# Expert slots of 96 tokens with five further slots, in place of 128 tokens with three

## The diff under test

A slot takes 96 tokens. Where tokens lie along partitions, the expert's operations use 96 of the 128; where they lie along columns, 96 of each 128. The stationary operand of the expert matmuls has 96 columns in place of 128, with the same 512 streaming columns. An expert may now need up to two further slots (more than 96, more than 192 tokens), so the table of overflows has 16 entries in place of 8, and five further slots may be used in place of three.

```diff
-EXTRA = 3
+CAP = 96
+EXTRA = 5
 SLOTS = NE + EXTRA + 1
+OVER = T // CAP
...
-        pick = sb("pick", [128, NB, 128], f32r)
+        pick = sb("pick", [128, NB, CAP], f32r)
...
+        def slots_of(v):
+
+            return v.rearrange("p (k t) -> p k t", t=128)[:, :, 0:CAP]
...
-                pool.indirect_dma_start(ar(A_ROWS, D), None, rows_d, bass.IndirectOffsetOnAxis(ap=place_in[:, :], axis=0))\
+                pool.indirect_dma_start(arena[0:CAP, A_ROWS:A_ROWS + D], None, rows_d, bass.IndirectOffsetOnAxis(ap=place_in[0:CAP, :], axis=0))\
...
-                nc.scalar.activation(ar(A_SG, EXP_F), pairs[0][:, 0:EXP_F], ACT.Silu).then_inc(S["gu_silu"], 1)
+                nc.scalar.activation(arena[0:CAP, A_SG:A_SG + EXP_F], pairs[0][0:CAP, 0:EXP_F], ACT.Silu).then_inc(S["gu_silu"], 1)
...
-                nc.scalar.activation(hid_hi[:, :], pairs[1][:, 0:EXP_F], ACT.Copy).then_inc(S["hid_hi_done"], 1)
+                nc.scalar.activation(slots_of(hid_hi[:, :]), slots_of(pairs[1][:, 0:EXP_F]), ACT.Copy).then_inc(S["hid_hi_done"], 1)
...
-                            ins = split_mm(pairs[0][:, g * EXP_F:(g + 1) * EXP_F], (hxh[:, a:a + 128], hxl[:, a:a + 128]),
+                            ins = split_mm(pairs[0][0:CAP, g * EXP_F:(g + 1) * EXP_F], (hxh[:, a:a + CAP], hxl[:, a:a + CAP]),
                                            (w[0][:, k, :], w[1][:, k, :]), kh == 0 and k == 0, kh == 1 and k == 3)
...
-                    ins = pe.transpose(pairs[1][:, k * 128:(k + 1) * 128], ar(A_HID + k * 128, 128), C("ident"))
+                    ins = pe.transpose(pairs[1][:, k * 128:k * 128 + CAP], arena[0:CAP, A_HID + k * 128:A_HID + (k + 1) * 128],
+                                       ident_cap)
...
-                            ins = split_mm(aux[:, half * 512:(half + 1) * 512], (hid_hi[:, o:o + 128], hid_lo[:, o:o + 128]),
+                            ins = split_mm(aux[0:CAP, half * 512:(half + 1) * 512], (hid_hi[:, o:o + CAP], hid_lo[:, o:o + CAP]),
                                            (w[0][:, 2 * k + half, :], w[1][:, 2 * k + half, :]),
                                            s == 0 and q == 0 and k == 0, s == EXP_STEPS - 1 and q == 1 and k == 1)
...
-            link(nc.vector.tensor_scalar(over, aux[:, 528:536], 128.0, None, ALU.is_gt))
+            for u in range(OVER):
+                link(nc.vector.tensor_scalar(over.rearrange("p (e u) -> p e u", u=OVER)[:, :, u:u + 1], aux[:, 528:536].unsqueeze(2),
+                                             float(CAP * (u + 1)), None, ALU.is_gt))
...
                 link(nc.vector.tensor_copy(cum[:, 0:1], over[:, 0:1]))
-                for e in range(1, 8):
+                for e in range(1, 8 * OVER):
                     link(nc.vector.tensor_tensor(cum[:, e:e + 1], cum[:, e - 1:e], over[:, e:e + 1], ALU.add))
...
-                link(nc.vector.tensor_tensor(tmp, comb_t[:, :, 0:8].unsqueeze(2).broadcast_to([128, 2, EXTRA, 8]), sel4, ALU.mult))
+                for b in range(NB):
+                    for u in range(OVER):
+                        ins = nc.vector.tensor_tensor(tmp[:, b, :, :].rearrange("p r (e u) -> p r e u", u=OVER)[:, :, :, u],
+                                                      comb_t[:, b, 0:8].unsqueeze(1).broadcast_to([128, EXTRA, 8]),
+                                                      sel.rearrange("p r (e u) -> p r e u", u=OVER)[:, :, :, u], ALU.mult)
+                link(ins)
...
-                        nc.vector.tensor_scalar(ar(A_PICKS + (c * NB + b) * 128, 128), C("iota"), pos_t[:, b, c:c + 1], None,
+                        nc.vector.tensor_scalar(ar(A_PICKS + (c * NB + b) * CAP, CAP), C("iota")[:, 0:CAP], pos_t[:, b, c:c + 1], None,
                                                 ALU.is_equal).then_inc(S["picks_done"], 1)
...
                     if first and 1 <= s <= 3:
-                        some_picks(4 * s - 4, 4 * s)
+                        some_picks(5 * s - 5, min(5 * s, SLOTS))
```

More of the change, by code:

```diff
@@ L91 @@
                ("swap", 128), ("cosq", 256), ("sinq", 256), ("cosi", 256), ("sini", 256), ("iota", 128),
-               ("invcnt", 64), ("far", 256), ("causal", 128), ("rev8", 8), ("iota8", 8), ("rep4", 128), ("place", 4)):
+               ("invcnt", 64), ("far", 256), ("causal", 128), ("rev8", 8), ("iota16", 16), ("back16", 16), ("rep4", 128), ("place", 4)):
     CONSTS[_n] = (_c, _w)
@@ L108 @@
 A_CUM = A_MISC + 400
-A_END = A_CUM + 256
+A_TAB = A_CUM + 256
+A_END = A_TAB + 400
 A_RAW = 0
@@ L507, in fetch @@
             def fetch(j):
-                nc.gpsimd.tensor_copy(place_in[:, :], place[:, bass.ds(j, 1)]).then_inc(S["place_in_set"], 1)
+                nc.gpsimd.tensor_copy(place_in[0:CAP, :], place[0:CAP, bass.ds(j, 1)]).then_inc(S["place_in_set"], 1)
                 pool.wait_ge(S["place_in_set"], j)
                 pool.sem_inc(pool_ready, 1)
-                pool.indirect_dma_start(ar(A_ROWS, D), None, rows_d, bass.IndirectOffsetOnAxis(ap=place_in[:, :], axis=0))\
+                pool.indirect_dma_start(arena[0:CAP, A_ROWS:A_ROWS + D], None, rows_d, bass.IndirectOffsetOnAxis(ap=place_in[0:CAP, :], axis=0))\
                     .then_inc(rows_in, 16)
             def put(j):
-                nc.gpsimd.tensor_copy(place_out[:, :], place[:, bass.ds(j, 1)]).then_inc(S["place_out_set"], 1)
+                nc.gpsimd.tensor_copy(place_out[0:CAP, :], place[0:CAP, bass.ds(j, 1)]).then_inc(S["place_out_set"], 1)
                 pool.wait_ge(S["place_out_set"], j + 1)
@@ L520, in put @@
                 pool.sem_inc(pool_ready, 1)
-                pool.indirect_dma_start(sum_d, bass.IndirectOffsetOnAxis(ap=place_out[:, :], axis=0), ar(A_OUT, D), None,
+                pool.indirect_dma_start(sum_d, bass.IndirectOffsetOnAxis(ap=place_out[0:CAP, :], axis=0), arena[0:CAP, A_OUT:A_OUT + D], None,
                                         compute_op=ALU.add).then_inc(sums_added, 16)
@@ L915, in hx_hi @@
                 act.wait_ge(S["gathered"], j + 1)
-                nc.scalar.activation(hT_hi[:, 0:4, :].rearrange("p k t -> p (k t)"), aux[:, 1024:2048], ACT.Copy)\
+                nc.scalar.activation(slots_of(hT_hi[:, 0:4, :].rearrange("p k t -> p (k t)")), slots_of(aux[:, 1024:2048]), ACT.Copy)\
                    .then_inc(S["hx_hi_done"], 1)
@@ L957, in output_hi @@
                 o = half * 512
-                nc.scalar.activation(hT_hi[:, 4 + 2 * half:6 + 2 * half, :].rearrange("p k t -> p (k t)"), aux[:, o:o + 512], ACT.Copy)\
+                nc.scalar.activation(hT_hi[0:CAP, 4 + 2 * half:6 + 2 * half, :].rearrange("p k t -> p (k t)"), aux[0:CAP, o:o + 512], ACT.Copy)\
                    .then_inc(S["oe_hi_done"], 1)
@@ L962, in _ @@
                 act.wait_ge(*((S["gathered"], 1) if h else (S["gathered_half"], 1)))
-                nc.scalar.activation(hT_hi[:, 2 * h:2 * h + 2, :].rearrange("p k t -> p (k t)"),
-                                     aux[:, 1024 + h * 512:1536 + h * 512], ACT.Copy)\
+                nc.scalar.activation(slots_of(hT_hi[:, 2 * h:2 * h + 2, :].rearrange("p k t -> p (k t)")),
+                                     slots_of(aux[:, 1024 + h * 512:1536 + h * 512]), ACT.Copy)\
                    .then_inc(S["hx_hi_done"] if h else S["hx_hi_half"], 1)
@@ L1455, in gather_first @@
                         for n, src in enumerate((act_lo, act_hi)):
-                            ins = pe.matmul(aux[:, 1024 + k * 128:1024 + (k + 1) * 128], src[:, b * D + k * 128:b * D + (k + 1) * 128],
+                            ins = pe.matmul(aux[:, 1024 + k * 128:1024 + k * 128 + CAP], src[:, b * D + k * 128:b * D + (k + 1) * 128],
                                             pick[:, b, :], start=(b == 0 and n == 0), stop=(b == 1 and n == 1))
@@ L1467, in index_slots @@
                     for b in range(NB):
-                        ins = pe.matmul(aux[:, 1024 + 3 * c:1027 + 3 * c], ar(A_PICKS + (c * NB + b) * 128, 128),
-                                        ar(A_SCORE + 240 + (b * SLOTS + c) * 3, 3), start=(b == 0), stop=(b == 1))
+                        ins = pe.matmul(aux[0:CAP, 1024 + 3 * c:1027 + 3 * c], ar(A_PICKS + (c * NB + b) * CAP, CAP),
+                                        ar(A_TAB + 200 + (b * SLOTS + c) * 3, 3), start=(b == 0), stop=(b == 1))
                 ins.then_inc(S["indexed_slots"], 1)
@@ L1474, in turn_rows @@
                 for k in range(KT):
-                    ins = pe.transpose(aux[:, 1024 + k * 128:1024 + (k + 1) * 128], ar(A_ROWS + k * 128, 128), C("ident"))
+                    ins = pe.transpose(aux[:, 1024 + k * 128:1024 + k * 128 + CAP], arena[0:CAP, A_ROWS + k * 128:A_ROWS + (k + 1) * 128],
+                                       ident_cap)
                 ins.then_inc(S["gathered"], 1)
@@ L1518, in turn_pick @@
                 for b in range(NB):
-                    ins = pe.matmul(pairs[0][:, b * 128:(b + 1) * 128], pick[:, b, :], ident_r[:, :], start=True, stop=True)
```

(72 more changed lines are left out.)

4 lines of the change are left out of this document (2 added, 2 removed).

## What the kernel has to compute

```python
D_MODEL = 1024
SEQ = 256
N_EXPERTS = 8
TOP_K = 2
D_FF_EXPERT = 3584

def swiglu(h, wg, wu, wd):
    return (jax.nn.silu(h @ wg) * (h @ wu)) @ wd

def moe_swiglu(h, router, wg, wu, wd):
    logits = (h @ router).astype(jnp.float32)
    top_val, top_idx = lax.top_k(logits, TOP_K)
    probs = jax.nn.softmax(top_val, axis=-1)
    combine = jnp.einsum('bske,bsk->bse', jax.nn.one_hot(top_idx, N_EXPERTS, dtype=jnp.float32), probs)
    out = jnp.zeros(h.shape, jnp.float32)
    for e in range(N_EXPERTS):
        out = out + combine[..., e:e + 1] * swiglu(h, wg[e], wu[e], wd[e]).astype(jnp.float32)
    return out.astype(h.dtype)
```

## The kernel as it stood

| | |
|---|---|
| median of three runs | 1787.57 us (1786.13 to 1788.45) |
| span of the profiled execution | 1784.6 us |
| TensorE busy (matmul) | 1740.4 us, 98% |
| TensorE weight load busy (overlaps the matmuls) | 1472.8 us, 83% |
| VectorE busy | 1485.7 us, 83% |
| ScalarE busy | 1148.2 us, 64% |
| DMA, mean over the span | 280 GB/s |
| chain that ended last | PE 78%, DVE 15%, ACT 4%, issue 2% |
| matmuls into `aux` of the down product, each of its three kinds | 448, of 512 columns |

### Profiler output for the unedited kernel

The page is one execution under the profiler, slowest core; times in us unless marked ns, Lnnn a source line. Parts: engine busy times, 40 slices in busy tenths (PEclk is TensorE's granted clock), DMA queues, the critical chain, the costliest instruction groups (busy, mean ns, idle before and its releaser), DMA issues.

```text
span 1784.6 us, 25322 instructions
## 1 busy us (share of the span) xinstructions
PE 1740.4 (98%) x9235; PEld 1472.8 (83%) x9235; DVE 1485.7 (83%) x1503; ACT 1148.2 (64%) x997; POOL 83.4 (5%) x99
## 2 busy tenths in 40 slices
PE   8999999999999989999999999999999999999997
PEld 8987777999999867777888888888888888888886
DVE  7998886544479988868879889898898898988987
ACT  5466664434354667646767777777777777777775
POOL 0200000000002000000010000000000000000000
PEclk9999999999999999999999999999999999999999
DMA  7644546655256445468989999999999999999994
GB/s 258 209 163 143 167 142 218 209 189 186 82 172 197 166 142 166 142 237 311 369 311 367 394 375 381 394 361 390 383 370 395 375 376 395 358 395 379 372 395 173
DMA packets 243720, 499.96 MB, mean 280 GB/s; under 512 B 20608, under 2 KB 53392, under 8 KB 243520
## 3 DMA queue, kind: packets, MB, share of 16 engines
q1 hardware_dynamic: 237648, 479.66, 74.7%
q0 software_dynamic: 6000, 19.34, 3.7%
HBM read 488.96 MB, written 7.88 MB: 278 GB/s over the span
## 4 chain that ended last, share of the span: by engine, by line
PE 78%; DVE 15%; ACT 4%; issue 2%; DMA 0%; SPq 0%; DVEq 0%; ACTq 0%
PE pair L1005 55%; PE aux L1005 20%; DVE lo_ring L1583 5%; PE pair L1498 1%; ACT hi_ring L562 1%; DVE arena L1701 1%; DVE arena L1827 1%; DVE arena L1841 1%; DVE small L1840 0%; DVE arena L1871 0%; PE aux L1475 0%; DVE mrg L1806 0%; DVE arena L1772 0%; DMA raw_ring<-in_w_in 0%; PE aux L1468 0%
## 5 line engine op out<-in xcount | busy, mean ns | idle before, releaser
L1583 DVE TENSOR_TENSOR lo_ring<-raw_ring,hi_ring 128x2048 fp32r<-128x2048 f32 (+1 forms) x275 | 621.3, 2262 | 114.9 <-ACT hi_ring L562 113.4
L562 ACT ACTIVATE hi_ring<-raw_ring 128x2048 fp32r<-128x2048 f32 (+1 forms) x275 | 520.7, 1895 | 239.2 <-PE pair L1005 164.6
L1583 DVE TENSOR_TENSOR lo_ring<-arena,hi_ring 128x2048 fp32r<-128x2048 f32 x183 | 418.3, 2289 | 76.1 <-ACT hi_ring L562 75.5
L1005 PE MATMUL pair<-lo_ring,hT_hi 128*128 128x512 f32 x1152 | 457.5, 397 | 6.1 <-DVE lo_ring L1583 4.4
L1005 PE MATMUL pair<-hi_ring,hT_hi 128*128 128x512 f32 x1152 | 449.1, 390 | 0.0
L1005 PE MATMUL pair<-hi_ring,hT_lo 128*128 128x512 f32 x1152 | 448.8, 390 | 0.0
L562 ACT ACTIVATE hi_ring<-arena 128x2048 fp32r<-128x2048 f32 x183 | 351.1, 1923 | 138.0 <-PE pair L1005 72.8
L1005 PEld LDWEIGHTS pair<-lo_ring,hT_hi 128*128 128x128 f32 x1152 | 216.3, 188 | 56.4 <-DVE lo_ring L1583 6.4
L1005 PEld LDWEIGHTS pair<-hi_ring,hT_hi 128*128 128x128 f32 x1152 | 216.2, 188 | 46.2
L1005 PEld LDWEIGHTS pair<-hi_ring,hT_lo 128*128 128x128 f32 x1152 | 216.5, 188 | 42.2
L1005 PE MATMUL pair<-hT_lo,hi_ring 128*128 128x256 f32 (+1 forms) x848 | 240.3, 283 | 3.5 <-DVE hT_lo L1624 3.5
(11 more groups left out here) (323 smaller groups left out, 1663.2 us busy)
## 6 DMA issues: line engine op xcount, KB each, us to landing
raw_ring<-in_mu SPq DMA_DIRECT2D x222, 512.0 KB, 5.9
arena<-in_mg SPq DMA_DIRECT2D x220, 512.0 KB, 6.1
raw_ring<-in_w_in SPq DMA_DIRECT2D x120, 512.0 KB, 4.4
arena<-in_md SPq DMA_DIRECT2D x114, 512.0 KB, 6.0
raw_ring<-in_md SPq DMA_DIRECT2D x110, 512.0 KB
raw_ring<-in_w_br SPq DMA_DIRECT2D x32, 512.0 KB, 4.4
raw_ring<-in_w_out SPq DMA_DIRECT2D x16, 512.0 KB, 4.7
raw_ring<-in_fg SPq DMA_DIRECT2D x12, 512.0 KB, 6.5
```

The costliest lines, as they stand in the source:

```text
L562: nc.scalar.activation(hi_ring[:, h, 0:cols], raw(slot)[:, 0:cols], ACT.Copy).then_inc(hi_ready, 1)
L1005: ins = pe.matmul(out, l, r, start=first and n == 0, stop=last and n == 2, skip_group_check=True)
L1583: nc.vector.tensor_tensor(lo_ring[:, h, 0:cols], raw(slot)[:, 0:cols], hi_ring[:, h, 0:cols].bitcast(f32), ALU.subtract).then_inc(lo_ready, 1)
```

## Timing with the edit

About level: a run takes 0.28% more time than it did.

The kernel after takes 1792.95 us (median of ten runs, 1790.61 to 1794.43) against 1787.19 us before, a ratio of 1.0028 with a 95% interval of 1.0020 to 1.0036: slower, by 5.8 us as the medians stand and by 5.0 us as the ratio does. Its profiled execution has a span of 1790.6 us, 6.0 us longer than before. Eight slots run in both kernels (448 down matmuls of each kind), so no further slot was used.

The account below looks back on a forecast made before the run. The prediction took TensorE's matmuls to set the pace in the expert stage. From 1787.6 us it took 9 us for quicker matmuls and added 2 us for table work: about 1780.5 us, range 1773 to 1787 us.

Parts of the forecast that it names:

- The pace of the expert matmuls: Expert stage: 96 stationary columns instead of 128 save 2.2 ns on each of 4032 matmuls, 9 us off the path.
- The table: First expert, VectorE nearly full: longer running sum, small operations and picks add about 3 us, 2 us reaching TensorE.
- The narrower copies and transposes: Expert steps: a few tenths of a us saved per step on engines not setting the pace, counted as nothing.
- DMA and splitting: Steady expert steps: panels, DMA bytes and splitting unchanged; TensorE never waits for them, even at a pace 1% higher.
- TensorE's matmuls set the steps: Expert stage: the chain of waits runs through TensorE's matmuls alone, about 227 ns each, one step taking 16.8 us.
- the ninth slot: Expert stage: over 96 tokens for one expert runs seven more steps, about 1898 us; chance one in twelve.
- Its milder one: Expert stage: pace does not depend on 32 columns, only table work is left, 1790 us; no change overall 0.21.

## Review

### Why the prediction was wrong

It forecast 1780.5 us (1773 to 1787), faster; the kernel took 1792.95 us, slower.

**The pace of the expert matmuls: the wrong sign, and the main cause.** The prediction took 9 us off because it expected 96 stationary columns to bring a matmul 2.2 ns earlier than 128. It cost time instead. With only the expert matmuls narrowed in the kernel before, the time went from 1787.39 to 1798.15 us, 10.8 us more; the matmul pace in the chain went from 227.4 to 230.0 ns, at the same granted clock of 1.00 and with no wait in front. The other way round, 128 columns put back into the changed kernel took it from 1792.95 to 1785.79 us, 7.2 us less. The failing step is the carrying over of one reading: in the mixer, where 256 columns stream, 48 stationary columns run 5.6 ns quicker than 128. In the expert stage, where 512 stream and the weights are the streamed operand, no narrower width ran quicker than 128. The table gives the time and the stretch of 49 steps from the first gather of a next expert's tokens to the last; the rows of 112, 64 and 48 columns are one run each, and the kernels of 64 and 48 leave out the results of a slot's further tokens. The stretch is the fairer measure, because the executions at 64 and 48 columns, like the one at 128, reached the expert stage 3.0, 1.6 and 1.5 us later than the one at 96:

| stationary columns (kernel after otherwise) | first to last gather, us | time, us |
|---|---|---|
| 128 | 825.7 | 1785.79 |
| 112 | 831.1 | 1790.39 |
| 96 (the change) | 833.3 | 1792.95 |
| 64 | 833.2 | 1793.80 |
| 48 | 848.1 | 1808.41 |

The cost of leaving 128 columns is shown. Its mechanism is not: neither a load that grows with its columns nor one fixed amount gives this row of numbers, and the mixer's opposite sign is unexplained, since the two places differ in the streamed length and in which operand stands still. One reading of it can be argued: where only 3 columns stream, a matmul with 128 stationary columns took 110 ns from start to start and one with 96 took 83 ns, so the stationary columns alone take nearly the 120.2 ns of a mixer matmul and half of the 227.4 ns of an expert matmul. That would say why width pays in the mixer and cannot pay in the expert stage; it does not say why narrower is slower there, and no run tests it.

**The table: right place, 2 us for 5 to 6.** The prediction let 2 us of VectorE's longer table reach TensorE. With the table of eight entries and three further slots put back and all else changed, the kernel took 1787.52 us against 1787.94 for the kernel before, so the table of sixteen costs 5.2 us by the ratios of times and 6.2 us by the spans. The prediction counted instructions, about 3 us of them. It did not follow what they do at TensorE: the first hidden values come 1.7 us later, TensorE idles 2.6 us for them in place of 1.5, and the granted clock, 1.00 until then, falls to 0.50 from 828 to 830 us, from its level of 2.4 GHz to that of 1.2. One matmul of the dip started 0.43 us after the one before, for 0.23 outside it. In the chain of the changed kernel these lines tell it, 12 matmuls in 4.35 us in place of 2.8:

```profile
826.29 0.55 PE pair L1506 x4
826.84 4.35 PE pair L1012 x12
831.27 1.93 ACT hi_ring L569
```

By the second step the delay had grown from 1.7 to 3.6 us; the picks and eight more index matmuls, and a longer stretch at the lower clock behind them, took it to 6.2 us. The dip after the wait is no fixed price of it: in the execution with 64 stationary columns TensorE idled the same 2.6 us, the granted clock stayed at 1.00, and the 12 matmuls took 2.78 us, 1.6 us less. The Trainium skill, page "TensorE: Matmul & The Clock Gate", section "What's actually happening", names both levels of that clock; the 0.43 us against 0.23 is their effect in this trace.

**The narrower copies and transposes: counted as nothing, and with the other narrowing worth about as much as the pace costs.** The prediction put them on engines that do not set the pace. Transposes run on TensorE, and the chain of waits holds them, in the very rows that the prediction read: four took 0.44 us in each step, and 0.33 us after. Over the 49 steps from the first gather to the last that is 5.4 us, and the eight transposes of each of seven gathers went from 0.87 to 0.66 us, 1.5 us more; the stretch is 6.6 us shorter in the changed kernel (833.3 us) than with the matmuls alone narrowed (839.9 us). Another part is in the first expert, where the index matmuls load 96 columns in place of 128: 48 of them took 6.51 us before, and 4.00 us with the same 48 narrowed. Only three columns stream past each, and there the pace goes with the stationary columns: at the full clock 110 ns from start to start at 128 and 83 ns at 96. That is 1.3 us of the 2.5; the rest is the clock, which fell to 0.50 amid the wider 48 and only behind the narrower ones.

**The sum as measured.** It is taken from the profiled executions, from the last VectorE subtraction ahead of the routing, which the change does not reach, to the end: 985.0 us in the kernel before, 995.4 with the expert matmuls alone narrowed, 984.5 with all narrowed and the old table, 990.9 in the changed kernel. So +10.4 us for the narrower stationary operand, -10.9 us for all other narrowing, +6.4 us for the table, together 5.9 us; the medians of the times differ by 5.8 us. The first term depends on what it is measured in: with 128 columns put back in the changed kernel the stretch was 983.3 us, 7.6 us less.

**What was right.** DMA and splitting did not start to set the pace, and TensorE's matmuls set the steps. Of the prediction's other outcomes, the ninth slot, its way to slower, did not run: down matmuls for eight slots are in both traces. Its milder one, a pace that does not depend on the columns and the table alone left, named 1790 us, and comes near 1792.95 us by luck: the pace does depend on them, the table cost more, and the transposes with the other narrowing gave back what the pace took.

**Weight loads.** The recorded load of a stationary operand fell from 188 ns at 128 columns to 162 at 96, and TensorE did not go faster for it. The Trainium skill, page "TensorE: Matmul & The Clock Gate", section "LDWEIGHTS (loading the stationary operand)", has the load time go with the number of columns, P / 1.2 ns. The recorded loads agree in slope, 0.81 ns a column for the page's 0.83; in length they do not, 188 ns for an estimate of 107 ns from the page at 128 columns, and there the measurement decides. The 110 and 83 ns from start to start with three streamed columns are near the page's figures (estimates of 107 and 80 ns). The same page, section "Weight-path perf modes — Fast Weight Load (FWL) and DoubleRow", has a quicker load only for all 128 columns and inputs that are not FP32. That 128 columns had the best pace goes the same way; but their recorded load was the longest, 64 columns were no quicker than 96, and 48 were slower, so no run here shows that this mode is the cause.

### What to carry to other kernels

A stationary operand narrower than 128 columns is not free under long streams: change that width alone and time it before building bookkeeping on it. A pace read at one streamed length and one choice of operands holds for that place only. Here the best tried version kept 96-token slots and narrow transposes and ran the matmuls at full width (1785.79 us, ratio 0.9990 with an interval of 0.9980 to 1.0000, so hardly quicker than the kernel before). A few serial VectorE operations in front of a busy TensorE cost their own length, and mostly a stretch at a lower clock after it. Where one execution is compared with another, count from the last point that both share: 1.4 to 3.0 us of difference were there before any changed work ran.

### What the runs showed of the hardware that was not expected

- In the expert matmuls, 128 stationary columns gave 227.4 ns from start to start, 96 gave 230.0, 64 gave 230.1 and 48 gave 233.5 to 235.6, while the recorded weight load fell from 188 ns at 128 columns to 122 at 48. In the mixer the order was the other way, 120.2 ns at 128 columns and 114.6 at 48.
- With 3 streamed columns the width did pay: 110 ns from start to start at 128 columns and 83 ns at 96, at a granted clock of 1.00, in the ratio of the columns. TensorE was busy with such matmuls throughout, and the granted clock fell all the same, from 1.00 to 0.50 at 892 us in the kernel before.
- Four transposes took 0.44 us with 128 rows and 128 streamed columns and 0.33 us with 96 of each; their stationary operand had 128 columns in both.
- After TensorE had idled 2.0 to 2.6 us for the first hidden values, the granted clock fell within the next 2 us in four kernels (at 48, 96, 112 and 128 columns), and it did not in a fifth that had idled 2.6 us (at 64 columns); after an idle of 1.3 to 1.5 us at the same place it did not fall in any of three. So the length of the idle time alone does not decide it.
